# Value pages loaded early and in three groups, and page pairs moved ahead in the order of a latent-attention stage

**Trace summary.** How to read it: one execution, slowest core, us unless ns; L and a number is a source line. 1 busy time by engine, 2 the same in 40 slices (tenths; PEclk the granted TensorE clock), 3 DMA queues, 4 the chain that set the end, 5 groups by cost and what they waited for, 6 DMA issues and landing times.

```text
span 1035.5 us, 17055 instructions
## 1 busy us (share of the span) xinstructions
PE 977.0 (94%) x6576; PEld 872.2 (84%) x6576; DVE 573.5 (55%) x1042; ACT 435.0 (42%) x792; POOL 141.0 (14%) x238
## 2 busy tenths in 40 slices
PE   6999989979985889999999999999999999999997
PEld 5998468769875658999977777778899999999997
DVE  6443787777574436884430003359965866444454
ACT  6424456642244224674140004434765655333343
POOL 3442000000124340000310005920000000000000
PEclk9999989988688889999999999999999999999999
DMA  8447001211245443544342432050153544344441
GB/s 325 155 175 285 16 7 50 88 37 57 90 130 168 146 156 122 202 165 163 122 155 90 163 156 89 1 213 2 42 185 123 204 163 163 123 163 163 163 163 47
DMA packets 33762, 135.37 MB, mean 131 GB/s; under 512 B 5257, under 2 KB 16777, under 8 KB 21010
## 3 DMA queue, kind: packets, MB, share of 16 engines
q1 hardware_dynamic: 26786, 116.71, 30.7%
q0 software_dynamic: 6896, 17.58, 5.1%
HBM read 130.11 MB, written 4.17 MB: 130 GB/s over the span
## 4 chain that ended last, share of the span: by engine, by line
PE 80%; DVE 9%; issue 4%; ACT 2%; POOLq 1%; DMA 1%; POOL 1%; SPq 0%; DVEq 0%; ACTq 0%
PE ps L833 18%; PE ps L801 15%; PE ps L803 14%; PE ps L802 14%; PE ps L1007 2%; PE ps L1008 2%; PE ps L1009 2%; POOLq L635 1%; PE ps L1161 1%; PE ps L1117 1%; PE ps L930 1%; DVE const L2435 1%; POOL arena L566 1%; DMA ring<-in_stream 1%; DMA arena<-in_ckv 1%
## 5 line engine op out<-in xcount | busy, mean ns | idle before, releaser
L833 PE MATMUL ps<-arena,ring 128*128 128x288 f32 x512 | 124.3, 406 | 0.0
L833 PEld LDWEIGHTS ps<-arena,ring 128*128 128x128 f32 x512 | 97.2, 190 | 26.8
L801 PE MATMUL ps<-nhi_split,hi_split 128*128 128x288 f32 x320 | 95.1, 297 | 0.1
L1007 PE MATMUL ps<-sq_split,hT_split 128*128 128x256 f32 (+1 forms) x256 | 82.8, 324 | 12.1 <-DVE pages_lo_split L2022 7.0
L803 PE MATMUL ps<-nhi_split,ring_split 128*128 128x288 f32 x320 | 94.1, 294 | 0.0
L1872 DVE TENSOR_TENSOR ring_split<-ring,hi_split 128x2048 fp32r<-128x2048 f32 x36 | 82.2, 2285 | 17.4 <-ACT hi_split L1453 17.4
L1453 ACT ACTIVATE hi_split<-ring 128x2048 fp32r<-128x2048 f32 x36 | 68.7, 1910 | 31.2 <-PE ps L803 22.7
L2229 DVE TENSOR_TENSOR hT<-hT,ps 128x288 f32<-128x288 f32 x24 | 10.8, 452 | 126.7 <-PE ps L833 94.5
L1008 PE MATMUL ps<-wuk_lo_split,hT_split 128*128 128x256 f32 (+1 forms) x256 | 79.0, 308 | 0.0
L1009 PE MATMUL ps<-sq_split,pages_lo_split 128*128 128x256 f32 (+1 forms) x256 | 78.9, 308 | 0.0
L801 PE MATMUL ps<-up_nhi_split,up_hi_split 128*128 128x288 f32 x256 | 76.2, 298 | 0.1
(11 more groups left out here) (394 smaller groups left out, 2461.9 us busy)
## 6 DMA issues: line engine op xcount, KB each, us to landing
ring<-in_stream SPq DMA_DIRECT2D x97, 1024.0 KB, 4.9
arena<-in_ckvT SPq DMA_DIRECT2D x64, 128.0 KB, 2.1
arena<-in_ckv POOLq DMA_DIRECT2D x49, 128.0 KB, 2.6
arena<-in_wu POOLq DMA_DIRECT2D x1, 2240.0 KB, 9.0
arena<-in_s POOLq DMA_DIRECT2D x4, 512.0 KB, 3.5
out_gla_s<-arena POOLq DMA_DIRECT2D x4, 512.0 KB, 2.9
arena<-in_ckv SPq DMA_DIRECT2D x15, 128.0 KB, 2.9
hT<-in_x SPq DMA_DIRECT2D x2, 576.0 KB, 4.3
```

The source lines that it names most:

```text
L801: pe.matmul(ps[:, 0:T], wh[:, k, col:col + P], xh, start=first and k == which[0], stop=False)
L833: mm = pe.matmul(ps[base:base + m, 0:T], wv[:, k, col:col + m], rhs(k), start=first and k == which[0], stop=last and k == which[-1])
L1007: pe.matmul(out, hi, wuk_hi[:, k, cols], start=start, stop=False, skip_group_check=True)
```

**Timings so far.**

| | before |
|---|---|
| time, median of 3 runs | 1036.35 us (1035.65 to 1038.83) |
| profiled execution | 1037.44 us, span 1035.5 us |
| TensorE (PE) matmuls busy | 977.0 us, 94% |
| VectorE (DVE) busy | 573.5 us, 55% |
| ScalarE (ACT) busy | 435.0 us, 42% |
| GpSimd (POOL) busy | 141.0 us, 14% |
| mean granted clock of TensorE | 0.965 |
| chain that ended last | PE 80%, DVE 9%, issue 4%, ACT 2% |
| HBM read, written | 130.11 MB, 4.17 MB |

**Reference program.**

```python
# samples: 8 sequences, 8 pages each of 128 past latents (256 wide), 8 heads
c_pages = cache_ckv[page_table]            # 64 pages of 128 x 256
k_nope  = einsum('ptc,chn->pthn', c_pages, w_uk)         # only its sum of squares is needed
score   = einsum('bthc,bkc->bhtk', q @ w_uk.T, c_pages) + rope_part
score  *= rsqrt(mean(k_nope**2, k_rope**2) + eps)        # per key and head
p       = softmax(concat(score, score_new))
o_lat   = einsum('bhtk,bkc->bhtc', p, c_pages)           # the "weighted values"
attn    = einsum('bhtc,chv->bthv', o_lat, w_uv)
# beside it
o, s = gla_recurrence(gq, gk, gv, lg, s0)  # chunks of 64, 4 heads, state 128 x 128
y    = concat([attn, rmsnorm(o) * silu(gr)]) @ w_out
```

**Modification.** The first 21 value pages go to the ring buffers of three weight units (out2, out3, up0_0), which are idle then; those three units are loaded behind the first weighted sum. The other pages come in three groups, each dealt to both queues with semaphores of its own. One more page pair stands at the head of the attention, and the numbers of all later pairs shift: 24 pairs are done by the end of the linear attention's output loop (20 before), still one a head in the loop, and eight follow it (12 before). The first half's key factors and scaled scores go into the loop. The low parts of the first two pages pass from VectorE to GpSimd, and the query columns are placed ahead of the keys' scaling. Around the two weighted sums the output tiles and maxima are put in a new order.

```diff
+EARLY = 21
+        early_slots = [view(ring[U[n] % RING], 0, 7 * 257, s=7, n=257) for n in ("out2", "out3", "up0_0")]
+        def value_page(n):
+            return early_slots[n // 7][:, n % 7] if n < EARLY else cpages[:, (n - EARLY) % SLOTS]
...
-        odd_pages = range(SLOTS + 1, NS * NPG, 2)
+        half_pages = NS * NPG // 2
+        first_pages = range(EARLY, half_pages)
+        second_pages = range(half_pages, EARLY + SLOTS)
+        last_pages = range(EARLY + SLOTS, NS * NPG)
...
# sync
                 for u in range(lo, hi):
-                    if u >= RING:
+                    if U["out2"] <= u <= U["up0_0"]:
+                        sp.wait_ge(main_ready, g.of["ol0"][2])
+                    elif u >= RING:
                         sp.wait_ge(main_ready, unit_done(u - RING))
...
-            first = U["up0_0"] + 1
+            first = U["out2"]
...
             page_pairs(0, NP)
-            value_pages(sp, page, odd_pages, lambda n: values_in_odd)
+            sp.wait_ge(gmix_ready, GH)
+            copied(sp, ("su", GH - 1, 0))
+            copied(sp, ("su", GH - 1, 1))
+            value_pages(sp, page, first_pages[1::2], values_first[1])
+            value_pages(sp, page, second_pages[1::2], values_second[1])
             sp.wait_ge(side_ready, g.of[("kb", NP - 1)][2])
             sp.dma_start(hT[:, :], ins["x_by_step"]).then_inc(x_again, 16)
+            sp.wait_ge(main_ready, g.of["ol0"][2])
+            value_pages(sp, page, last_pages[1::2], values_last[1])
             weights(first, len(UNITS))
...
# gpsimd
+            for p in range(AHEAD):
+                pool.wait_ge(page_hi, p + 1)
+                pool.tensor_tensor(pages_lo[:, p % 4].rearrange("p j k n -> p (j k n)"), pages[:, p % 4].rearrange("p j k n -> p (j k n)"),
+                                   as_whole(pages_hi[:, p % 4].rearrange("p j k n -> p (j k n)")), ALU.subtract).then_inc(first_split, 1)
...
+            for v in early_slots:
+                pool.memset(v[:, :, 256:257], 1.0).then_inc(value_ones, 1)
+            value_pages(pool, page, range(EARLY), values_early)
...
-            value_pages(pool, page, [n for n in range(NS * NPG) if n not in odd_pages], lambda n: values_in[n // 32])
+            value_pages(pool, page, first_pages[0::2], values_first[0])
+            value_pages(pool, page, second_pages[0::2], values_second[0])
+            pool.wait_ge(main_ready, g.of["ol0"][2])
+            value_pages(pool, page, last_pages[0::2], values_last[0])
...
# tensor
             rope_scores(0)
             pairs(0, 1)
+            rope_scores(1)
+            pairs(1, 2)
...
             for h in range(H):
-                pairs(h + 1, h + 2)
+                pairs(h + 2, h + 3)
...
-                    pairs(9, 10)
-            pairs(10, 11)
+                    pairs(10, 11)
+            pairs(11, 13)
...
-            pairs(11, 14)
-            pe.wait_ge(gla_ready, 4)
+            pairs(13, 18)
+            pe.wait_ge(gla_ready, 3)
...
-                    pairs(14 + h // 2, 15 + h // 2)
+                    pairs(18 + h // 2, 19 + h // 2)
...
+                pe.wait_ge(gla_ready, 4)
+                p = 20 + h
...
-            pairs(20, 23)
+            pairs(24, 29)
             rows_of_maxima(0)
-            pairs(23, 24)
+            pairs(29, 30)
             maxima_everywhere(0)
-            pairs(24, 29)
+            pairs(30, NP)
             weighted_values(0)
-            pairs(29, 30)
-            latents_up(0)
...
-            pairs(30, NP)
             pe.wait_ge(gmix_ready, GH)
             out_linear(0)
+            rows_of_maxima(1)
+            latents_up(0)
             out_linear(1)
-            rows_of_maxima(1)
             maxima_everywhere(1)
             out_linear(2)
             weighted_values(1)
...
# scalar: the linear attention's decays, and the first half's key factors
-            act.activation(ebl, bT, ACT.Exp, scale=1 / 16).then_inc(decay_ready, 1)
             act.activation(kt, dT, ACT.Exp, scale=-1 / 16).then_inc(decay_ready, 1)
             act.activation(kd, kd, ACT.Exp, scale=1 / 16).then_inc(decay_ready, 1)
-            act.wait_ge(decay_ready, 1)
+            squared_keys(13, 14)
+            act.activation(ebl, bT, ACT.Exp, scale=1 / 16).then_inc(decay_ready, 1)
+            act.wait_ge(decay_ready, 3)
...
                 rsqrt((tA, tB)[h % 2], ("oss", h))
+                if h == 1:
+                    key_factors(0)
...
# vector: the query columns ahead of the keys' scaling
-            for h in range(H):
-                copied(dve, ("kss", h))
-            V.tensor_tensor(kh[0:NOPE], kh[0:NOPE], r96[0:NOPE], ALU.mult).then_inc(kh_ready, 1)
-            V.tensor_tensor(kh[64:96], r96[64:96], bc(tB[64:96].unsqueeze(1), [32, H, T]), ALU.mult).then_inc(kh_ready, 1)
...
-            for p in range(AHEAD):
-                lo_page(p)
             dve.wait_ge(wuk_split, 2)
...
+            for h in range(H):
+                copied(dve, ("kss", h))
+            V.tensor_tensor(kh[0:NOPE], kh[0:NOPE], r96[0:NOPE], ALU.mult).then_inc(kh_ready, 1)
+            V.tensor_tensor(kh[64:96], r96[64:96], bc(tB[64:96].unsqueeze(1), [32, H, T]), ALU.mult).then_inc(kh_ready, 1)
...
             for i, (o, x) in enumerate(((kt, gk), (kd, gk), (qt, gq))):
-                dve.wait_ge(decay_ready, i + 2)
+                if i == 2:
+                    key_sums(13, 14)
+                dve.wait_ge(decay_ready, (1, 2, 4)[i])
...
+                if h == 0:
+                    key_squares(0)
+                if h == 2:
+                    scaled_scores(0)
```

More of the change, by code:

```diff
@@ L187, in plan @@
         if h % 2:
-            pairs(14 + h // 2, 15 + h // 2)
+            pairs(18 + h // 2, 19 + h // 2)
     for h in range(GH):
-        main(("ka", 16 + h, 0), 2)
+        p = 20 + h
+        main(("ka", p, 0), 2)
         main(("go", h), 2)
-        main(("ka", 16 + h, 1), 2)
-        side(("kb", 16 + h))
+        main(("ka", p, 1), 2)
+        side(("kb", p))
         side(("oss", h))
@@ L515, in program @@
         y_out = sem("y_out")
-        values_in_odd = sem("values_in_odd")
-        odd_pages = range(SLOTS + 1, NS * NPG, 2)
-        values_in = [sem(f"values_in{i}") for i in range(2)]
+        values_early = sem("values_early")
+        values_first = [sem(f"values_first{i}") for i in range(2)]
+        values_second = [sem(f"values_second{i}") for i in range(2)]
+        values_last = [sem(f"values_last{i}") for i in range(2)]
+        half_pages = NS * NPG // 2
+        first_pages = range(EARLY, half_pages)
+        second_pages = range(half_pages, EARLY + SLOTS)
+        last_pages = range(EARLY + SLOTS, NS * NPG)
         evacuated = [sem(f"evacuated{i}") for i in range(8)]
@@ L563, in value_pages @@
             for n in which:
-                if n >= SLOTS:
-                    eng.wait_ge(main_ready, g.of["ol0"][2])
-                eng.dma_start(cpages[:, n % SLOTS, 0:256], ins["ckv"][bass.ds(page(n), 1)].rearrange("o p n -> (o p) n")).then_inc(done(n), 16)
+                eng.dma_start(value_page(n)[:, 0:256], ins["ckv"][bass.ds(page(n), 1)].rearrange("o p n -> (o p) n")).then_inc(done, 16)
         def blocks_of(i, j=None):
@@ L1017, in first_heads @@
                         pe.wait_ge(wuk_split, 2)
-                    pe.wait_ge(page_split, p + 1)
+                    if p < AHEAD:
+                        pe.wait_ge(first_split, p + 1)
+                    else:
+                        pe.wait_ge(page_split, p + 1 - AHEAD)
                 ps = bank(("ka", p, j))
@@ L1048, in _ @@
             ready(mm, "snew")
-            rope_scores(1)
             scores(0)
             for h in range(H):
-                pairs(h + 1, h + 2)
+                pairs(h + 2, h + 3)
                 if h < 2:
@@ L1123, in _ @@
                 ready(mm, ("go", h))
-                first_heads(16 + h, 1)
-                last_heads(16 + h, 1)
+                first_heads(p, 1)
+                last_heads(p, 1)
                 ps = bank(("oss", h))
@@ L1151, in weighted_values @@
                 copied(pe, "ctok")
[L1152 to L1155, removed]
+                pe.wait_ge(value_ones, 5)
+                if c == 0:
+                    pe.wait_ge(values_early, 16 * EARLY)
+                for i in range(2):
+                    if c == 0:
+                        pe.wait_ge(values_first[i], 16 * len(first_pages[i::2]))
+                    else:
+                        pe.wait_ge(values_second[i], 16 * len(second_pages[i::2]))
+                        pe.wait_ge(values_last[i], 16 * len(last_pages[i::2]))
                 ps = bank(f"ol{c}")
@@ L1160, in weighted_values @@
                         at, n = 32 * (b - 4 * c), NPG * b + kk
-                        mm = pe.matmul(ps[at:at + 32, 0:257], S[:, kk, b], cpages[:, n % SLOTS], start=False, stop=kk == NPG - 1 and b == 4 * c + 3,
```

(73 more changed lines are left out.)

32 lines of the change are left out of this document (12 added, 20 removed).

**Predicted.** TensorE was taken to bound the stretch from 100 to 540 us, idling only where something is late. Terms of 13 + 4 + 4.5 + 3 + 3 = 27.5 us off 1036.35 gave about 1009 us, range 1001 to 1019.

**After the run.** Change in run time: -3.2%.

| | before | after |
|---|---|---|
| time, median | 1037.47 us (1035.65 to 1038.83, 4 runs) | 1003.31 us (1002.75 to 1008.06, 4 runs) |
| ratio, 95% interval | 1 | 0.9682 (0.9647 to 0.9717) |
| profiled execution's span | 1035.5 us | 1001.3 us |
| PE busy | 977.0 us | 965.4 us |
| DVE, ACT, POOL busy | 573.5, 435.0, 141.0 us | 572.5, 435.2, 140.7 us |

The account below looks back on a forecast made before the run.

Parts of the forecast that it names:

- the query columns: Query columns beside the key weights, placed ahead of two long key multiplications and two pages' low parts: 4.5 us less.
- the decay stage: Decay stage: one more page pair ahead and key sums one multiplication earlier take 3 us off the 7.0 us low-part wait.
- the value pages: Ahead of the weighted sums: 21 pages loaded early and the rest over two queues take off 13 us.
- the maxima: Transposes around the first weighted sum: the first need not wait, the second hides partly behind that sum; 4 us less.
- the clock: TensorE's clock, low beside idle time (0.67 from 360 to 370 us), partly comes back: 3 us less.
- its 0.59: Output loop: keeps its small matmuls, one pair a head, and so its clock of 0.59.
- The way to end slower: 3 MB of late weights delay the output projection while VectorE's added work stretches the output loop: about 1042 us, chance 0.03.

**Why the prediction was right, and where its terms were off.**

The forecast was 1009 us, 1001 to 1019; measured were 1003.3 us. The direction and the range held. The sum of five terms was 27.5 us against 34.2 us measured. Two terms, the query columns and the decay stage, came as forecast; three did not. That the total stayed in the range is in part luck: the value pages gave 4.0 us less than forecast, the maxima 1.8 and the clock 8.6 us more, and up to 4.6 us of the clock's part are a draw of the traced executions.

**The main cause.** TensorE reached the two weighted sums late for two reasons at once, and the change removed both. Before, 32 value pages of 1.13 us of issuing each began only when the linear attention was done, and the page pairs with the maxima ended late too. With the value pages' part alone the kernel took 1027.3 us, and 1021.7 us when the whole first group went through GpSimd's queue and no page was late any more; with the new order alone it took 1035.6 us, with both 1003.3 us, against 1036.5 to 1038.7 us before. The order alone turned the pairs' head start into 35.7 us of waiting for pages (14.4 us before); with only the early loading taken back out of the whole change the time was 1026.2 us. So the pages by themselves are worth 9 to 17 us, the order by itself nothing, and the order another 18 us where the supply keeps up. The forecast added up terms as if each stood alone; that is sound for the whole change and would have been wrong for the order alone.

**Value pages, forecast 13 us.** The forecast took nearly the whole wait for value pages off. It fell from 14.4 to 5.4 us, 9.0 us. The first sum did not wait for pages any more; the step that failed is the one on the second sum: "The last nine, started behind the first weighted sum, need about 8 us, about what the three output tiles and the maxima between the sums take." The first sum ended at 320.4 us, the tiles and maxima were done at 328.3 us, which is the 8 us of the forecast, and the last page landed only at 333.4 us: the nine needed 13.0 us. SyncE did not start its value pages when the loop ended at 291 us: it was on its page pairs until 305.9 us, and so its last four pages began at 325.2 us, 4.8 us behind the first sum. And the pages shared the DMA engines with 1.15 MB of activations and 3 MB of weights; the last one took 5.0 us to land, where the quickest took 2.1. With that traffic held back the wait was 2.0 us; with three of SyncE's pages dealt to GpSimd, so that SyncE's last ones began 1.9 us behind the first sum, it was 6.8 us. The forecast had put the late weights down as a danger for the output projection, which had its units in time; the traffic, weights and activations together, hurt the pages beside it. From 326 to 338 us the changed kernel's DMA engines moved 353 to 422 GB/s in steps of two microseconds, at a DMA share of 0.98 to 1.06. The Trainium skill's page "DMA: Bandwidth & Descriptors" (section "Specifications") gives 435 GB/s as the fabric's ceiling and about 358 GB/s as a core's limit at HBM, the latter as half of a stack's rate for two cores. The trace, with one core running, stays under the first and is above the second in five of the six steps.

**Maxima, forecast 4 us.** The first of the two transposes of the maxima was to wait no more, the second to be hidden in part. The waits fell from 6.4 to 0.6 us, 5.8 us: the second was hidden nearly whole behind the first sum and an output tile. This is the order's doing: with the pages alone 6.1 us stayed, with the order alone none.

**Query columns, forecast 4.5 us.** VectorE was to place them before it scales the keys. Right: the wait of 5.1 us went, and the first page pair started 4.3 us earlier. With this part taken back, and the low parts of the first two pages back on VectorE, the wait returned and the kernel took 1009.4 us, 6.1 us more; the intervals of the two ratios overlap (0.9667 to 0.9797 and 0.9647 to 0.9717), and it is the trace that shows it.

**Decay stage, forecast 3 us.** One more page pair was to cover VectorE's chain for the decays, which delays a page's low part. Right: the wait of 7.0 us became 3.3, with the order alone too, while it stayed at 7.0 with the pages alone.

**Clock, forecast 3 us.** This is the term that was mis-sized most. The named waits make 9.0 + 5.8 + 5.1 + 3.7 = 23.6 us of the 34.2 between the profiled executions, and small waits took 1.0 us back. The other 11.6 us are put down to the clock: the same 6576 matmuls were busy 977.0 us before and 965.4 us after, as the profile counts it (the ends of matmuls are modelled in it). Of these, 7.7 us lie between the first page pair and the MLP outside the output loop, in the page pairs and the sums (0.7 us were lost ahead of that): the first weighted sum's products, for one, took 3.7 us instead of 5.6, as they no longer came out of an idle stretch at 0.50. The other 4.6 us came in the output loop, of which the forecast said that it "keeps its small matmuls and its one pair a head, and so its 0.59". The matmuls it kept; the clock is not a property of the loop. Before, it was down from about 254 us on, most of the time to the loop's end, after from about 265 us on. But in two kernels with the same program up to that point the loop took 48.8 and 42.8 us, so these are a draw of the execution at least in part, and over nine traces the new order's loops are no shorter than the old one's by more than 0.6 us on average. How much of the clock the change itself brings is left open: the kernel before showed a mean clock of 0.956 to 0.970 in 37 executions, the changed one 0.976 to 0.984 in four, and no run separates the gaps filled elsewhere from the loop's draw. The lowest execution seen of each, 1030.4 and 1002.8 us, are 27.6 us apart, nearer to the forecast's 27.5 than the medians are.

**The way to end slower.** The forecast named the three late weight units, which might hold up the output projection, and an output loop stretched by VectorE's added work. TensorE waited for nothing in the loop and for no weights in the output projection. Weights and activations together cost the second sum about 3 us.

**What to carry to other kernels.**

A product that needs two supplies starts with the later of them, so bringing one forward pays only until the other is the last: list, for each such meeting point, when every chain that ends there would end, and forecast from the latest. When filler work is moved ahead of a load, the load must be moved too, or the filler's time turns into a wait. Before counting a queue's issues from the event that allows them, look at what stands ahead of them in that queue, and add up the bytes of all transfers that the same event sets free.

**What the runs showed of the hardware.**

TensorE's clock falls here while the profile shows no idle time of the engine. In the output loop, where a head's 8 products of 4 columns, its state products and one page pair alternate, PE is busy 10.00 of 10 us in the records (their ends are modelled, so gaps between small matmuls can hide in them) and the granted clock of the changed kernel goes from 1.00 to between 0.53 and 0.67 in steps of 10 us and to 0.50 in steps of 4 us, at its lowest the lower of its two levels (1.2 of 2.4 GHz). When this begins differs between executions: in three kernels with the same program up to the loop's end, 260 to 270 us ran at 0.60, 0.78 and 0.88, and the loop took 48.8, 44.3 and 42.8 us. Over all nine traces it took from 42.8 to 53.6 us. The 37 executions of the kernel before spread from 1030.4 to 1044.5 us, with mean clocks from 0.970 to 0.956, and time and clock go together with a correlation of -0.90. A difference of under about 8 us between two such kernels can't be read from a few executions without the clock beside it: the six executions of one kernel lie at 999.4 to 999.8 and at 1007.4 to 1008.0 us. The Trainium skill's page "TensorE: Matmul & The Clock Gate" (Part 1) says that the gate knows two rates only, and that how many matmuls run slow at a kernel's start varies from run to run of the same kernel. The rows agree with the first in that no stretch is below 0.50 or above 1.00; for the second they show such a variation in the middle of a kernel, with a spread of 14 us in 1037.

A value page of 128 KB landed in 2.1 to 2.9 us while the DMA engines moved 176 GB/s (the last pages with the other traffic held back, 320 to 330 us), and in up to 6.4 us while they moved 396 GB/s. GpSimd's queue, which mostly issued one every 1.13 to 1.14 us, took 2.7 us for one there. Why is not shown: with the first group on GpSimd alone it also took 2.7 us for one, from 336.3 to 339.1 us, while the engines moved 162 to 233 GB/s.
